# A fifth slab place for the memory queries, and one shared f32 buffer for the memory rows

## What was changed

The slab x0 goes to a new place W4, in the area where `x_tok` lay, and is loaded after the last `M_mm` and ahead of GpSimd's `ce` work. x1 takes place 0 after the main keys, kv2 place 1 after the queries, and the later slabs of places 0 and 1 swap. The two memory rows tiles share one f32 buffer `mxf`: the second is loaded when the first has been scaled, squared by ScalarE in the middle of the query decays, and scaled by GpSimd after the loads of kv0 and kv1. TensorE transposes the first after query block 3 and the second after block 7, where it was 3 and 5. The memsets of `Qp`, which W4 overlaps, wait for the last block that reads x0. The norm weights signal another semaphore.

```diff
@@ -30,13 +30,13 @@
 KPERM = np.concatenate([np.arange(256), np.arange(288, 384), np.arange(256, 288)])
 
 SLABS = {"k": ("in", C_BK, 384, 0, None), "q": ("in", C_BQ, 384, 1, ("WT", 1)), "v0": ("v", 0, 384, 2, None),
-         "v1": ("v", 384, 384, 3, None), "x0": ("in", C_XQ, 384, 0, ("k_mm", "m", 2, 2)),
-         "x1": ("in", C_XQ + 384, 384, 1, ("q_mm", 2, 2)), "kv0": ("kv", 0, 384, 2, ("S_mm",)),
-         "kv1": ("kv", 384, 384, 3, ("S_mm",)), "kv2": ("kv", 768, 256, 0, ("xq_mm", 2, 2)),
+         "v1": ("v", 384, 384, 3, None), "x0": ("in", C_XQ, 384, 4, ("M_mm", 15)),
+         "x1": ("in", C_XQ + 384, 384, 0, ("k_mm", "m", 2, 2)), "kv0": ("kv", 0, 384, 2, ("S_mm",)),
+         "kv1": ("kv", 384, 384, 3, ("S_mm",)), "kv2": ("kv", 768, 256, 1, ("q_mm", 2, 2)),
          "bg0": ("in", C_BG, 384, 2, ("kv_mm", "k", 2)), "bg1": ("in", C_BG + 384, 384, 3, ("kv_mm", "v", 0, 1)),
-         "x2": ("in", C_XQ + 768, 256, 0, ("kv_mm", "v", 1, 1)), "ag1": ("in", C_AG + 384, 384, 1, ("g_mm", "xg", 1, 2)),
-         "ag0": ("in", C_AG, 384, 2, ("g_mm", "bg", 2, 2)), "au0": ("in", C_AU, 384, 0, ("g_mm", "xg", 3, 2)),
-         "au1": ("in", C_AU + 384, 384, 1, ("g_mm", "ag", 5, 2)), "av0": ("in", C_AV, 384, 2, ("g_mm", "ag", 2, 2)),
+         "x2": ("in", C_XQ + 768, 256, 1, ("kv_mm", "v", 1, 1)), "ag1": ("in", C_AG + 384, 384, 0, ("g_mm", "xg", 1, 2)),
+         "ag0": ("in", C_AG, 384, 2, ("g_mm", "bg", 2, 2)), "au0": ("in", C_AU, 384, 1, ("g_mm", "xg", 3, 2)),
+         "au1": ("in", C_AU + 384, 384, 0, ("g_mm", "ag", 5, 2)), "av0": ("in", C_AV, 384, 2, ("g_mm", "ag", 2, 2)),
          "av1": ("in", C_AV + 384, 384, 3, ("xs_sc", 3))}
 
 GATES = {"bg": [("bg0", 0), ("bg0", 128), ("bg0", 256), ("bg1", 0), ("bg1", 128), ("bg1", 256)],
@@ -187,12 +187,11 @@
         ex_p.append(sb("ex_p2", [128, 256], F32))
 
         area(BR0)
-        mxf0 = sb("mxf0", [128, D], F32)
-        mxsb = [sb("mxsb0", [128, D], BF16)]
+        W.append(sb("W4", [128, 16, 384], BF16))
         hmT = sb("hmT", [128, 16, 256], BF16)
-        mxf1 = sb("mxf1", [128, D], F32)
-        mxsb.append(sb("mxsb1", [128, D], BF16))
-        assert place["at"] <= BR0 + 32768
+        mxf = sb("mxf", [128, D], F32)
+        mxsb = [sb(f"mxsb{i}", [128, D], BF16) for i in range(2)]
+        assert place["at"] <= W0
 
         area(K0)
         xf = [sb(f"xf{i}", [128, D], F32) for i in range(3)]
@@ -571,8 +570,8 @@
                 bq = take(("q", b, c))
                 feat(bq, 128, hT, t0, n, w, c * 128, "q_mm", b, c)
                 held[bq] = ("qin", b, c)
-                if j in (3, 5):
-                    rows_tr(17 + (j - 3) // 2)
+                if j in (3, 7):
+                    rows_tr(17 + j // 7)
 
             w = slab("x0")
             for c in range(4):
@@ -844,8 +843,10 @@
                         act.wait_ge(S["xtr"], at("xtr", i - 8, 1))
                     out, src = x_tok[:, i % 8, :], xf[ROW_BUF[i]]
                 else:
-                    act.wait_ge(S[("in7", "in6")[i - 17]], at(("in7", "in6")[i - 17]))
-                    out, src = mxsb[i - 17][:], (mxf0, mxf1)[i - 17]
+                    act.wait_ge(S["in7"], at("in7", i - 17))
+                    if i == 18:
+                        act.wait_ge(S["G"], at("G", "m", 2, 2))
+                    out, src = mxsb[i - 17][:], mxf
                 act.activation(out=out, in_=src[:], func=AF.Square, accum_out=nss[:, i:i + 1]).then_inc(S["ss"], up("ss", i))
 
             def values(*items):
@@ -997,8 +998,8 @@
 
             for j in range(9):
                 key_decays(j)
-                if j in (4, 6):
-                    square(17 + (j - 4) // 2)
+                if j == 5:
+                    square(17)
             act.wait_ge(S["G"], at("G", "m", 2, 2))
             act.activation(out=dec[:, :, 0:8], in_=G[:, :, 127:1024:128], func=AF.Exp, scale=1.0 / 16).then_inc(S["dec"], up("dec", "p"))
             act.activation(out=dec[:, :, 8:24], in_=G[:, :, 1031:1152:8], func=AF.Exp, scale=1.0 / 16).then_inc(S["dec"], up("dec", "s"))
@@ -1010,6 +1011,8 @@
                 else:
                     act.wait_ge(S["kout"], at("kout", "m", *main_blocks()[7 + j][::-1]))
                 act.activation(out=ex["exg"][i][:], in_=G[:, c, t0:t0 + n], func=AF.Exp, scale=1.0 / 16).then_inc(S["exq"], up("exq", b, c))
+                if j == 4:
+                    square(18)
             act.wait_ge(S["qin"], at("qin", 2, 2))
             for c in range(4):
                 for b in range(3):
@@ -1190,7 +1193,7 @@
             dve.wait_ge(S["pq"], at("pq", "zero"))
             for p, (r0, rn) in enumerate(PIECE_ROWS):
                 dve.memset(pq[r0:r0 + rn, p:p + 1], 96.0 ** -0.5).then_inc(S["pq"], up("pq", p))
-            dve.wait_ge(S["nw"], last("nw"))
+            dve.wait_ge(S["cdma"], at("cdma", "nw"))
             for i in range(6):
                 features(i)
             dve.wait_ge(S["ws"], last("ws"))
@@ -1255,8 +1258,8 @@
                 for p in (2 * c, 2 * c + 1):
                     dve.scalar_tensor_tensor(out=qin[:, p, t0:t0 + n], in0=P[bank_of["q", b, c]][:, 0:n], scalar=pq[:, p:p + 1], in1=ex["exg"][i][:],
                                              op0=ALU.mult, op1=ALU.mult).then_inc(S["qin"], up("qin", b, c) if p % 2 else up("qin", b, c, "a"))
-                if j in (3, 5):
-                    features(17 + (j - 3) // 2)
+                if j in (3, 7):
+                    features(17 + j // 7)
             dve.tensor_reduce(out=quadmask[:], in_=blockmask[:].rearrange("p (g j) -> p j g", g=4), axis=AX.X, op=ALU.add).then_inc(S["sT"], up("sT", "quads"))
             for j in range(8):
                 dve.wait_ge(S["kst"], at("kst", j))
@@ -1500,7 +1503,7 @@
                 if i < 17:
                     dst, src = x_tok[:, i % 8, :], xf[ROW_BUF[i]]
                 else:
-                    dst, src = mxsb[i - 17][:], (mxf0, mxf1)[i - 17]
+                    dst, src = mxsb[i - 17][:], mxf
                 pool.tensor_scalar(out=dst, in0=src[:], scalar1=nrs[:, i:i + 1], scalar2=1.0, op0=ALU.mult, op1=ALU.mult
                                    ).then_inc(S["xsb"], up("xsb", i))
 
@@ -1554,6 +1557,7 @@
                 if i == 15:
                     pool.wait_ge(S["xsb"], at("xsb", 15))
                     load("q")
+            load("x0")
             for j, (c, b) in enumerate(main_blocks()):
                 t0, n = TB[b]
                 pool.wait_ge(S["G"], at("G", "m", b, c))
@@ -1573,12 +1577,12 @@
                                              in0=G[:, c, 1031:1152:8].unsqueeze(2).broadcast_to([128, 16, 8]),
                                              in1=G[:, c, 1024:1152].rearrange("p (m i) -> p m i", m=16), op=ALU.subtract)
                 ins.then_inc(S["ce"], up("ce", b, c))
-                if j in (5, 7):
-                    rows(17 + (j - 5) // 2)
-            load("x0")
+                if j == 6:
+                    rows(17)
+            load("x1")
             load("kv0")
             load("kv1")
-            load("x1")
+            rows(18)
             load("kv2")
 
             def zeros():
@@ -1586,6 +1590,7 @@
                     if j == 0:
                         pool.wait_ge(S["xtr"], at("xtr", 18, 1))
                     pool.memset(kobs[j][:], 0.0).then_inc(S["Qz"], up("Qz", "k", j))
+                pool.wait_ge(S["xq_mm"], at("xq_mm", 2, 2))
                 for j in range(4):
                     pool.memset(Qp[j][:], 0.0).then_inc(S["Qz"], up("Qz", j))
 
@@ -1743,7 +1748,7 @@
                 sp.dma_start(out=xf[j][:], in_=src[t * 128:(t + 1) * 128, :]).then_inc(S[f"in{j}"], up(f"in{j}", i, by=16))
 
             load_rows(0)
-            sp.dma_start(out=normw[:], in_=dr["normw"]).then_inc(S["nw"], up("nw", by=16))
+            sp.dma_start(out=normw[:], in_=dr["normw"]).then_inc(S["cdma"], up("cdma", "nw", by=16))
             load_rows(1)
             sp.wait_ge(S["v0_1"], at("v0_1"))
             load_rows(2)
@@ -1758,8 +1763,9 @@
             sp.dma_start(out=wo_b[:], in_=dr["b_onorm_w"].partition_broadcast(128)).then_inc(S["cdma"], up("cdma", "wo", by=16))
 
             sp.wait_ge(S["M_mm"], at("M_mm", 15))
-            sp.dma_start(out=mxf0[:], in_=dr["mem"][0:128, :]).then_inc(S["in7"], up("in7", by=16))
-            sp.dma_start(out=mxf1[:], in_=dr["mem"][128:256, :]).then_inc(S["in6"], up("in6", by=16))
+            sp.dma_start(out=mxf[:], in_=dr["mem"][0:128, :]).then_inc(S["in7"], up("in7", 0, by=16))
+            sp.wait_ge(S["xsb"], at("xsb", 17))
+            sp.dma_start(out=mxf[:], in_=dr["mem"][128:256, :]).then_inc(S["in7"], up("in7", 1, by=16))
             def load_state(s):
                 if s >= 10:
                     sp.wait_ge(S[f"so{s % 10}"], at(f"so{s % 10}", s - 10))
```

## The computation

```python
h = rmsnorm(x, norm_w)                       # D_MODEL 2048
proj = h @ w_in                              # 5648 columns in ten groups
a_u, a_v, a_g, b_q, b_k, b_v, b_r, b_g, x_q, x_g = jnp.split(proj, split_points(), axis=-1)
...
o_b, s_new = gla(b_q, b_k, b_v, log_a, s0)   # gated linear attention, in chunks
m = rmsnorm(mem, mem_norm_w) @ w_mem_kv      # 256 memory tokens, 2048 to 1024 columns
mk, mv = jnp.split(m, 2, axis=-1)
o_x = memory_attention(x_q, mk, mv)          # 4 heads of 128, softmax over 256 tokens
branches = jnp.concatenate([a_o * silu(a_g), o_b * silu(b_g), o_x * silu(x_g)], axis=-1)
y = x + branches @ w_out                     # then a final rmsnorm
```

## Baseline

| | us |
|---|---|
| median of 3 runs | 666.53 (665.13 to 722.05) |
| the profiled execution | 671.37 |
| its span on the slowest core, core 2 | 670.0 |
| spans of the eight cores | 661.0 to 670.0 |
| PE busy | 630.4 (94%) |
| DVE, ACT, POOL busy | 277.0, 221.0, 176.7 |
| GpSimd's DMA queue (software_dynamic) | 44.18 MB, 48.9% of 16 engines' span |

### Its profile

How to read it: one execution, slowest core, us unless ns; L and a number is a source line. 1 busy time by engine, 2 the same in 40 slices (tenths; PEclk the granted TensorE clock), 3 DMA queues, 4 the chain that set the end, 5 groups by cost and what they waited for, 6 DMA issues and landing times.

```text
span 670.0 us, 13211 instructions; the slowest of 8 cores (661.0 to 670.0 us)
## 1 busy us (share of the span) xinstructions
PE 630.4 (94%) x4869; PEld 382.8 (57%) x4869; DVE 277.0 (41%) x525; ACT 221.0 (33%) x493; POOL 176.7 (26%) x264
## 2 busy tenths in 40 slices
PE   4599988999999979999999999999999999999995
PEld 2366667755666648555556666666655544444443
DVE  1127566565445003333225544256335553433334
ACT  3148455675511112211125545353312202111122
POOL 4448551002520043022054543332221100000001
PEclk7889998999999979999999999999999999999998
DMA  8999966003099976999867599399999423453333
GB/s 181 232 289 311 250 165 77 2 1 90 37 103 161 211 92 110 211 210 212 172 116 128 91 154 169 52 146 144 185 223 165 73 87 126 169 192 142 125 126 125
DMA packets 60893, 98.04 MB, mean 146 GB/s; under 512 B 2720, under 2 KB 45728, under 8 KB 56096
## 3 DMA queue, kind: packets, MB, share of 16 engines
q0 software_dynamic: 47184, 44.18, 48.9%
q1 hardware_dynamic: 13360, 52.65, 23.5%
q10 hardware_dynamic: 288, 0.39, 0.2%
HBM read 125.49 MB, written 15.89 MB: 211 GB/s over the span
## 4 chain that ended last, share of the span: by engine, by line
PE 75%; DMA 14%; POOL 4%; issue 3%; ACT 2%; DVE 1%; SPq 0%; ACTq 0%; DVEq 0%; POOLq 0%
PE P L354 36%; PE P L820 19%; PE P L360 8%; DMA W<-w_in 4%; DMA xf<-xp 4%; PE P L529 3%; DMA W<-w_v 3%; DMA ck<-ckT 2%; POOL x_tok L1504 2%; PE P L409 2%; DMA xf<-xpre 1%; PE T L378 1%; PE P L659 1%; PE P L564 1%; POOL nrs L1498 1%
## 5 line engine op out<-in xcount | busy, mean ns | idle before, releaser
L354 PE MATMUL P<-hT,W 128*128 128x384 bf16 x1536 | 262.1, 328 | 4.8 <-DMA W<-w_in 3.5
L354 PEld LDWEIGHTS P<-hT,W 128*128 128x128 bf16 x1536 | 147.8, 98 | 103.3 <-issue 12.4
L820 PE MATMUL P<-wo,branchT 128*128 128x512 bf16 (+1 forms) x592 | 124.7, 373 | 0.0
L820 PEld LDWEIGHTS P<-wo,branchT 128*128 128x128 bf16 x592 | 57.8, 98 | 66.3
L910 ACT ACTIVATE branchT<-P 128x384 bf16<-128x384 f32 x48 | 23.4, 490 | 100.6 <-PE P L354 95.2
L1441 DVE TENSOR_TENSOR ysl<-P,xres 128x512 f32<-128x512 f32 (+1 forms) x37 | 25.1, 677 | 73.8 <-PE P L820 73.7
L427 PE MATMUL P<-W,hT 128*128 128x384 bf16 x288 | 50.5, 332 | 0.5 <-DVE hT L1149 0.5
L360 PE MATMUL P<-W,hT 128*128 128x384 bf16 x288 | 48.2, 326 | 0.0
L849 ACT ACTIVATE x_tok<-xf 128x2048 bf16<-128x2048 f32 x17 | 32.5, 1909 | 47.6 <-DMA xf<-xp 34.6
L1122 ACT ACTIVATE xres<-ysl 128x2048 f32<-128x2048 f32 x8 | 15.3, 1910 | 95.0 <-DVE ysl L1441 95.0
L1149 DVE TENSOR_TENSOR hT<-T,normw_c 128x1024 bf16<-128x1024 bf16 x18 | 21.1, 1218 | 45.1 <-PE T L378 45.1
(11 more groups left out here) (190 smaller groups left out, 757.3 us busy)
## 6 DMA issues: line engine op xcount, KB each, us to landing
W<-w_in POOLq DMA_DIRECT2D x12, 1536.0 KB, 22.6
xf<-xp SPq DMA_DIRECT2D x8, 1024.0 KB, 13.9
xf<-xpre SPq DMA_DIRECT2D x8, 1024.0 KB, 11.1
wo<-w_out POOLq DMA_DIRECT2D x4, 2048.0 KB, 46.5
xres<-xp SPq DMA_DIRECT2D x8, 1024.0 KB, 5.3
yp<-ysl SPq DMA_DIRECT2D x8, 1024.0 KB, 4.1
S0f<-s SPq DMA_DIRECT2D x16, 288.0 KB, 9.3
ss<-S0f SPq DMA_DIRECT2D x16, 288.0 KB, 7.9
```

Source lines behind the costliest of these rows:

```text
L354: ins = pe.matmul(P[b][0:m, 0:n], lhsT=w[:, k, c0:c0 + m], rhs=act_T[:, k, t0:t0 + n], start=(k == 0), stop=(k == 15))
L820: ins = pe.matmul(P[b][:, 0:n], lhsT=branchT[:, k, t * 128:(t + 1) * 128], rhs=wo[c0 // 512][:, k, c0 % 512:c0 % 512 + n], start=(k == 0), ...
```

## Timing with the edit

About level: a run takes 0.24% less time than it did.

| | before | after |
|---|---|---|
| median, us (22 runs each) | 667.69 | 666.27 |
| ratio to before | | 0.9976, 95% interval 0.9966 to 0.9987 |
| span of the profiled execution, us | 670.0 (core 2) | 663.7 (core 0) |
| spans of the eight cores, us | 661.0 to 670.0 | 659.2 to 663.7 |

The ratio leaves out the slow runs, in which the cores of a die show a lower granted clock (one of before at 722 us, six of after at 720 to 778), while the medians take in all 22. The kernel is faster by 0.24%, about 1.6 us, where 3.5 us were forecast. The two profiled executions lie 6.3 us apart; that is the luck of one execution of before, not the effect: it took 671.4 us, and 21 of the 22 timed runs of before took 665.1 to 669.3.

A forecast was written before the change was run, and what follows sets the result against it. TensorE, 94% busy, was taken as the bound; removing the x1 stall and low clock gains at most 6 us on the slowest core, of which 3.5 us were taken off the 666.53 us median: 663.0 us, range 659.5 to 667.0.

The forecast's parts named there:

- main mechanism: Around the memory queries: TensorE waits 3.48 us for slab x1 on core 2; the change removes stall and low clock everywhere.
- The direction and the class, within 2%: Whole kernel: a faster median, 663.0 us; chance 0.95 of within 2%, 0.02 of faster by over 2%.
- It named two things: Load of x1, memory queries: it waits for the last query block and leaves GpSimd at 213.61 us behind x0, kv0, kv1.
- The term of 2.5 us for the low clock: After core 2's stall for x1, granted clock 0.50 from 240 to 245 us costs about 2.5 us more.
- the sum: Whole kernel: slowest core gains 6 us at most, the others 1 to 3; 3.5 us taken off the unprofiled median.
- later slabs shift with TensorE: Behind the memory queries: later slabs move along with TensorE, so the gain should stay; no separate size given.
- What was feared: Memory row transposes: second rows land late, TensorE waits some 5 us, low clock returns, time 670 us; no separate chance given.

## Afterwards

### Why the prediction was right in its main mechanism and wrong in its size

- **The main cause of the gain is the wait for the slab x1, and it is shown.** Before, TensorE stood idle for x1 on seven of the eight cores, 0.2 to 3.5 us, in the middle of the memory queries. After, no core waits for it, and the stretch from the main keys to the memory keys fell from a mean of 86.9 us (85 to 91) to 84.6 (84 to 85.5). With the memory rows' part alone, and all slabs loaded as before, waits of up to 2.9 us were there and the ratio to before was 0.9988, with 1 in its interval; with x0's early load to the fifth place added they were gone and the ratio was 0.9947. Between these two kernels, on one chip, lie 2.7 us (669.1 and 666.4). The direction and the class, within 2%, were forecast rightly.

- **What makes x1 late was half wrong in the prediction.** It named two things: x1 waits for the last query block, and it stands behind x0, kv0 and kv1 in one queue. Only the second counts. With x1's issue put off by 7.7 us more, TensorE went on at 239.81 us instead of 239.95: nothing changed. With x1 issued as late as before and only x0 out of the queue, the wait was zero. And with x0 at its old time but x1 ahead of kv0 and kv1, it was zero as well. The four slabs take the queue from 184 to 240 us, and x1 lands when those ahead of it are through. The Trainium skill, DMA: Bandwidth & Descriptors, section "Two DMAs through the same engine are not ordered", says that within one queue of one DMA engine descriptors start in order, though a later one may complete before an earlier one has written; the run with the later issue agrees with the order of the starts, 239.81 against 239.95 us.

- **The term of 2.5 us for the low clock was right where the wait is long.** Before, core 2 waited 3.5 us and then ran at a granted clock of 0.50, the 1.2 GHz level, for 5 us; its stretch from main keys to memory keys is 2.8 us longer than the 84.4 us of a core that waits for nothing plus the wait. With x1 held back three cores that waited 2.7 to 3.4 us paid 1.6 to 1.8 us beyond the wait, and three that waited 1.5 to 1.6 us paid at most 0.4 us beyond it, with the clock at 1.00 on the one shown. Over all profiles the clock fell behind the six waits of 2.4 us and more, and behind none of 2.1 us or less did a core pay for it. That price goes only to the cores that waited longest.

- **The step that failed is the sum: at most 6 us on the slowest core, cut to 3.5 us, all of it kept.** Measured were about 1.6 us on the chip of the result (0.9976, 0.9966 to 0.9987). On two others it was 3.5 us (0.9947 for the memory rows' part with x0 moved, 0.9948 for the whole change), but there the kernel before was slower from the start. The term that was mis-sized is what the kernel before loses to the wait in an ordinary run. It was taken from one profiled execution, in which the slowest core lost some 6 us. That execution took 671.4 us, where 21 of the 22 timed runs of before on the chip of the result took 665.1 to 669.3, so cutting the 6 us to 3.5 was too small a cut. On the two other chips before takes 670.1 and 670.5 us, while the changed kernel takes 666.3 on the first chip and 666.7 on the one other where the whole change ran (666.4 and 666.8 for x0 moved): what differs is how much there is to remove. The absolute time, 663.0, was too low by 3.3 us: 1.2 us since the three runs' median of before, 666.53, became 667.69 over 22 runs, and 2.1 us since the medians fell by 1.4 us and not by 3.5. Why before loses less to the wait on the first chip is open; there is one profile of it from there.

- **A second step, that later slabs shift with TensorE "so the gain should stay", was wrong by about 1.1 us per core.** In the other profiles without the wait some 0.9 to 2 us came back, also where the gain was 3.5 us, so it doesn't explain the shortfall on the first chip by itself. The stretch with the sample keys grew from 69.4 to 69.9 us and that behind the last output matmul from 7.55 to 8.2. With the wait, the cores of a pair ended some 4 us apart (4.1 in the mean), as one of them had waited longer; without it 2.3 us. Pairs whose cores reach the end within 2 us of each other take 8.4 us for the last scaling and stores, those over 3 us apart 7.6 us, in 12 and 18 pairs. In the clearest close pair the store rate falls from 391 to 118 GB/s; in the distant pair shown it holds at 316 GB/s and more, but so it does in one close pair, 1.5 us apart. The same goes for the loads of sample keys: the later core of a pair took 70.5 us for that stretch in the kernels without the wait, 69.7 in those with it. The likely reading is that cores that no longer lag behind their partners meet them at the memory. The Trainium skill, HBM Reference, section "Specifications (TRN2)", says that the two cores of a domain share its bandwidth, 716 GB/s; the traces fit a cost of the partner, but a fall to 118 GB/s is far below half of that, so an even share does not describe it. No run held one core of a pair back on purpose, so the contention is not shown by an experiment and rests on this order of 32 pairs and on the rates; three of the 18 distant pairs also have a core at 8.1 or 8.2 us, which is not explained.

- **What was feared did not come.** The shared buffer for the memory rows, the late scaling behind the slab loads and the x0 load beside the first memory rows brought no wait: the second rows were scaled from 198 us and transposed near 208, and after the change the profile lists no wait of TensorE between 190 and 236 us, in the queries, on any core.

### What to carry to other kernels

When a load lands late, look at what stands ahead of it in its queue before touching the event it waits for: the order of issue is as good a lever as another buffer. Here, putting x1's load ahead of two slabs wanted later gave 0.9957 of the time with the early x0 left out, and the early x0 with x1 left last gave 0.9954, both with the memory rows' part, which alone gave 0.9988. Price a wait that differs from core to core over all cores and several executions, with the clock loss added only where the wait is long, and check first whether the profiled execution is an ordinary one: here it took 671.4 us, and 21 of 22 timed runs 665.1 to 669.3. Be ready to give back some of the gain where two cores that share a memory come to move together.

### What the runs showed of the hardware that was not expected

- A DMA issue put off by 7.7 us left the landing where it was (239.81 against 239.95 us), as the slabs ahead kept the queue busy.
- Final stores of 1.05 MB ran at 316 to 398 GB/s on a core whose partner was 5 us away, and fell to 118 to 173 GB/s for over a microsecond on one whose partner was 0.9 us away; the last landing took 4.8 us instead of 3.1. One pair 1.5 us apart showed no such fall.
- The kernel with the wait took 667.7, 670.1 and 670.5 us on three chips, and the kernels without it 666.3, 666.4 and 666.7 us. Chip and hour of the runs were not separated.
- The granted clock fell behind TensorE's six waits of 2.4 to 3.5 us in an otherwise busy stream (to 0.50 behind the longest) and stayed at 1.00 behind one of 2.1 us. The same stretch cost 1.5 to 2.8 us more than the wait in the six and 0.2 us more in the other.
